# Second expert pass: eight places for gathered rows, a ring of four V tiles, gate loads of eight expert tiles

## What was changed

The number of places for gathered rows, `SLOTS`, goes from 12 to 8: two batches of four in place of three. The ring of V tiles `v_raw` goes from two to four, and a load of the gate matrix brings the gates of eight expert tiles in place of four, still in a ring of two.

```diff
-SLOTS = 12
+SLOTS = 8
@@ experts_stage
-    RU, RV, RG, EG = us.SIZE, 2, 2, 4
+    RU, RV, RG, EG = us.SIZE, 4, 2, 8
```

## The program it belongs to

```python
def block(hb):
    ...
    e = i1 * N_KEYS + i2
    gate = jax.nn.softmax(cv, -1)
    act = jax.nn.gelu(jnp.einsum('td,thkd->thk', hb, lp['peer_u'][e]).astype(jnp.float32))
    return jnp.einsum('thk,thkd->td', (gate * act).astype(hb.dtype), lp['peer_v'][e])
```

## The kernel as it stood

| what | before |
|---|---|
| median time | 2784.13 us |
| profiled execution, its own time | 2798.72 us |
| its span | 2796.9 us |
| mean granted TensorE clock | 0.939 |
| TensorE busy, of the span | 91% |
| VectorE, ScalarE, GpSimd busy, of the span | 53%, 38%, 29% |
| ScalarE `v_hi<-v_raw`, one | 1.06 us |
| `v_raw`, `u_raw`, `gate_matrix` loads, each | 512 KB |
| GpSimd waiting for the mixing (L2631 <- L2685), 1580 to 2690 us | 74.2 us, 41 times |

### One profiled run, no edit

How to read it: one execution, slowest core, us unless ns; L and a number is a source line. 1 busy time by engine, 2 the same in 40 slices (tenths; PEclk the granted TensorE clock), 3 DMA queues, 4 the chain that set the end, 5 groups by cost and what they waited for, 6 DMA issues and landing times. The chain is left out here.

```text
span 2796.9 us, 52287 instructions
## 1 busy us (share of the span) xinstructions
PE 2546.8 (91%) x20574; PEld 2154.5 (77%) x20574; DVE 1495.4 (53%) x3931; ACT 1053.0 (38%) x1851; POOL 813.7 (29%) x782
## 2 busy tenths in 40 slices
PE   7986887898965998799999989799999999999999
PEld 6985874786544987799999989677777777777768
DVE  3356444313754323448999976455555555555544
ACT  2123111213632120224444468544444444444442
POOL 0000000000000000001110188577767776777720
PEclk8997996897885999999999999899999999999999
DMA  3210000622202212135566646899999999999951
GB/s 116 83 43 22 4 5 17 191 86 65 74 14 83 76 53 68 61 98 183 184 188 185 191 151 219 299 369 373 353 358 346 361 364 358 346 355 356 364 207 44
DMA packets 208077, 511.28 MB, mean 183 GB/s; under 512 B 31970, under 2 KB 100322, under 8 KB 206370
## 3 DMA queue, kind: packets, MB, share of 16 engines
q1 hardware_dynamic: 151522, 340.04, 35.9%
q0 software_dynamic: 56320, 167.98, 16.0%
HBM read 463.49 MB, written 48.56 MB: 183 GB/s over the span
## 5 line engine op out<-in xcount | busy, mean ns | idle before, releaser
L2368 POOL TENSOR_TENSOR wide<-wide,sif 128x2048 f32<-128x2048 f32 (+1 forms) x10 | 52.7, 5268 | 1564.1 <-DVE wide L2484 1564.1
L2631 POOL DMA_INDIRECT dots<-dots,place x320 | 318.8, 996 | 182.1 <-issue 84.8
L2635 POOL DMA_INDIRECT v_row<-in_peer_v,expert x320 | 320.7, 1002 | 97.5 <-issue 97.5
L2233 PE MATMUL ps<-h_hi,u_hi 128*128 128x320 f32 x1024 | 321.4, 314 | 11.1 <-DVE u_lo L2390 11.1
L2233 PE MATMUL ps<-h_lo,u_hi 128*128 128x320 f32 x1024 | 317.7, 310 | 0.0
L2233 PE MATMUL ps<-h_hi,u_lo 128*128 128x320 f32 x1024 | 317.6, 310 | 0.0
L2657 PE MATMUL ps<-h_hi,u_hi 128*128 128x256 f32 x1024 | 298.6, 292 | 11.3 <-DVE u_lo L2766 11.3
L2657 PE MATMUL ps<-h_lo,u_hi 128*128 128x256 f32 x1024 | 290.7, 284 | 0.0
L2657 PE MATMUL ps<-h_hi,u_lo 128*128 128x256 f32 x1024 | 290.3, 283 | 0.0
L2774 DVE TENSOR_TENSOR v_lo<-v_raw,v_hi 128x256 fp32r<-128x256 f32 x512 | 183.5, 421 | 174.2 <-ACT v_hi L2715 174.2
L2657 PEld LDWEIGHTS ps<-h_hi,u_hi 128*128 128x128 f32 x1024 | 195.8, 191 | 84.8 <-issue 68.2
(11 more groups left out here) (497 smaller groups left out, 5319.3 us busy)
## 6 DMA issues: line engine op xcount, KB each, us to landing
u_raw<-in_peer_u SPq DMA_DIRECT2D x256, 512.0 KB, 7.1
v_raw<-in_peer_v SPq DMA_DIRECT2D x128, 512.0 KB
dots<-dots SPq DMA_DIRECT2D x128, 160.0 KB, 1.8
g<-gate_matrix SPq DMA_DIRECT2D x32, 512.0 KB, 9.1
wt<-in_w_in SPq DMA_DIRECT2D x24, 512.0 KB, 3.6
pages<-in_cmp_pages SPq DMA_DIRECT2D x64, 128.0 KB, 2.0
kv_pages<-in_sel_pages SPq DMA_DIRECT2D x64, 128.0 KB, 2.0
wt<-in_w_zg SPq DMA_DIRECT2D x16, 512.0 KB, 3.5
```

Of the source, the lines that this page charges most:

```text
L2233: mm = nc.tensor.matmul(k.bank(j % 2, TX), lhs, r[:, c, TD:T], start=c == 0 and p == 0, stop=c == KD - 1 and p == 2)
L2368: nc.gpsimd.tensor_tensor(hot4, hot4, which, ALU.mult).then_inc(numbered, 1)
L2631: nc.gpsimd.indirect_dma_start(dots[:, s:s + 1], None, dots_flat, bass.IndirectOffsetOnAxis(f.place[:, s:s + 1], 0)).then_inc(d_got[s % SL ...
L2635: nc.gpsimd.indirect_dma_start(v_row(s), None, v_rows, bass.IndirectOffsetOnAxis(f.expert[:, s:s + 1], 0)).then_inc(v_got[s % SLOTS], 16)
```

## Expected

The prediction took TensorE, full in the second expert pass, as the bound. Eight places make a 22.4 us refill loop against 21.0 us for three steps, 5.6 us lost eight times: 2784 + 45 = 2829 us, range 2795 to 2880.

## Measured

Change in run time: +3.4%.

The changed kernel takes 2882.53 us (median of four runs, 2868.78 to 2890.93) against 2785.77 us before (2783.57 to 2794.07): a ratio of 1.0337, 95% interval 1.0284 to 1.039, so it is slower by some 97 us.

A forecast was written before the change was run, and what follows sets the result against it.

The forecast's parts named there:

- GpSimd's issues in the loop: Refill loop: issue starts 0.3 us behind the mixing; eight issues some 1.25 us apart, last dots leaving 7.5 us after the first.
- TensorE is full before, so deeper rings bring nothing: Second expert pass: TensorE busy 100.00 us of 100, so deeper V and gate rings can remove no wait.
- The start loses some 3 us: Start of the stage: two V tiles and twice the gates more load before the first step, costing an estimated 3 us.
- The loop is 22.4 us: Gather refill with eight places: mixing, issue, landing of dots, gelu and gating up to the next-but-one batch's mixing take 22.4 us.
- Four of five distances are 21.0 us and lack 1.4 us, 5.6 us in sixteen steps: Mixing of b to b+2: three steps give 21.0 us, four links of five lack 1.4 us; eight times 5.6 us, 45 us.
- A late gelu also holds up the rounding for the main product: ScalarE during mixing: a late gelu delays its rounding for the main product, which may add to the loss; no size given.
- Transfers that crowd less may take from it: DMA during mixing: less crowded transfers may reduce the loss; no size given.
- The strongest way to the other side: Gathers: rows land in under 6 us, the loop fits three steps, time 2782 us; chance of within 0.2% was 0.13.

## Looking back

### Why the prediction was right in mechanism and wrong in size

The main cause of the slowdown is the refill loop of the gathers. With eight places a batch of four tokens may be gathered only once the batch two before it has been mixed, and issue, landing, gelu, gating and mixing then take longer than the three steps in which TensorE comes back for it. Eight places alone, with the small V and gate rings, took 2893.78 us against 2785.79 us before; ten places took 2792.01 us, at a ratio of 1.0002 (0.9986 to 1.0019). Twelve places, with only the dots gathered as late as eight places allow, took 2882.16 us, so it is the late gather and not the number of places. With the dots of the changed kernel gathered one batch earlier it still took 2872.1 us: there the rows bind, whose last one landed 8.3 us after its issue where TensorE waited for it. The direction, the place and the mechanism were forecast; the size wasn't. Forecast were 2829 us (2795 to 2880), measured 2882.53 us: 97 us of loss in place of 45, and the range was missed by 2.5 us. What failed are terms of the sum: GpSimd's issues in the loop were put too short (7.8 us, measured 8.5 to 9.5), and the lower clock behind gaps (15 us) was not in it at all.

- "TensorE is full before, so deeper rings bring nothing": held as far as it was tried. TensorE was busy 896.68 of 897 us, and with ten places the gate loads of eight tiles changed nothing (2790.44 against 2792.01 us). Four V tiles beside ten places were not tried.
- "The start loses some 3 us": the right kind, too small. From the first gathered row's issue to the first mixing passed 17.0 us before and 23.3 us after. With eight places but small rings it was 17.1 us, with ten places and large gate loads 17.9 us, so it takes the ring of four V tiles, alone or together with the large gate loads: four V loads now stand in the queue ahead of the first gates, and VectorE's first wait for gates is 9.0 us in place of 2.4 us (4.4 us with the large gate loads alone).
- "The loop is 22.4 us" (5.0 of mixing, 0.3 to the first issue, 7.5 to the last dots' issue, 6.6 to their landing, 3 to the mixing): the step that failed first. Five batches take eight steps, so a batch stands first to fifth in a pattern that repeats. Means over batches 5 to 75 from the timelines of the two profiled executions, in us:

| batch b in the pattern | b to b+2, before | after | mixing of b | to first issue | to last dots' issue | to gelu | to mixing of b+2 |
|---|---|---|---|---|---|---|---|
| first | 21.54 | 23.68 | 5.02 | 0.30 | 8.49 | 6.91 | 2.95 |
| second | 21.54 | 24.64 | 5.25 | 1.88 | 7.64 | 7.07 | 2.81 |
| third | 21.54 | 24.53 | 5.02 | 0.30 | 8.41 | 6.14 | 4.65 |
| fourth (four steps) | 27.16 | 27.85 | 5.54 | 0.97 | 7.92 | 7.40 | 6.02 |
| fifth | 21.54 | 22.99 | 5.02 | 0.41 | 8.05 | 6.71 | 2.80 |

Behind the first, second and fifth the mixing follows the gelu by 2.8 to 3.0 us, as forecast, so these are the loop itself: 23.7, 24.6 and 23.0 us. The term that was put too short is GpSimd's. It was reckoned from an unhurried batch: 7.8 us from the end of a mixing to the last dots' issue, measured 8.8, 9.5 and 8.5 us. The second batch is mixed one step behind the first, and GpSimd is then still issuing for the first; and a gather issue took 1.08 us (dots) and 1.04 us (rows) on average in place of 1.00 us. From that issue to the gelu it took 6.7 to 7.1 us in place of 6.6. Behind the third the mixing follows the gelu by 4.65 us, and TensorE waited there in only 5 of 14 cases: it comes late by itself, put back by the batch in between, for which it waited in all 14 cases.

- "Four of five distances are 21.0 us and lack 1.4 us, 5.6 us in sixteen steps": the first of these numbers was wrong too, the other way. It came from a mean step, and the three-step distance before was 21.54 us. With it the forecast's own loop lacks 0.9 us, and the sum gives some 28 us, an estimate, in place of 45. So that the forecast came as near as it did is in part luck. Measured: the four grew by 2.1, 3.1, 3.0 and 1.5 us, 2.4 on average, and the distance of four steps by 0.7 us, 4 x 2.4 + 0.7 = 10.3 us in sixteen steps, eight times, 82 us; the mixing did take 81 us more. Some 2.5 of the 10.3 us, an estimate from the table (4.65 less 2.8 of the third, and the 0.7 of the fourth), are not a batch's own loop but the lateness of the batch in between, which the sum left out.
- Not in the sum at all: the clock. 15 of those 81 us are not gaps but work at a lower clock. The windows view of the changed kernel shows one case:

```profile
2256.00:2260.00 4.00, 3.05 (x22) 2.58 (x18) 0.00 (x0) 0.00 (x0) 2.83 (x3) 1.00 0.99 358
2260.00:2264.00 4.00, 1.00 (x8) 0.10 (x8) 2.56 (x9) 3.54 (x7) 3.00 (x4) 0.95 0.74 246
2264.00:2268.00 4.00, 4.00 (x21) 3.58 (x18) 2.76 (x8) 1.95 (x5) 2.80 (x2) 0.62 0.86 285
2268.00:2272.00 4.00, 4.00 (x26) 2.52 (x25) 1.82 (x6) 2.87 (x6) 1.88 (x2) 1.00 0.92 339
...
2264.00:2267.00 3.00, 3.00 (x17) 2.75 (x14) 2.39 (x7) 1.16 (x2) 2.69 (x2) 0.50 0.82 257
```

The columns are the stretch, its length, the busy time of TensorE's matmuls and weight loads, VectorE, ScalarE and GpSimd, the granted clock, the DMA share and GB/s. TensorE works 1.00 of the 4 us from 2260 us on: it waits 3.95 us for the gated dots of one batch. In the next 4 us, in which it is busy throughout, the mean granted clock is 0.62, and for the first 3 of them it is 0.50, which is the 1.2 GHz level; then it is full again, 2.4 GHz. By the Trainium skill, "TensorE: Matmul & The Clock Gate", section "What's actually happening", the clock has just these two levels and falls to the lower one after idling; the trace agrees, with 0.50 behind the wait of 3.95 us. At another batch the eight mixing matmuls took 1.89 us behind a wait of 2.65 us, and 1.04 us in the kernel before.

The budget closes in the two profiled executions: 81 us more of mixing and 6 us more at the start, less 17 us in the stages before it, whose program is unchanged, and 1 us behind it, give the 70 us between their spans. The medians lie 97 us apart, since the profiled execution of the kernel before was 13 us slower than its median and that of the kernel after 14 us faster. Why the unchanged stages differ by 17 us between two executions is not shown.

Two side remarks of the forecast and its way to the other side:

- "A late gelu also holds up the rounding for the main product": it does, VectorE's splitting of V (`v_lo`) waited 399 us for ScalarE's rounding (`v_hi`) in place of 167 us (between 1800 and 2680 us), but TensorE's own waits on the main product's operands were 0.5 us in all while it mixed. The price was paid at the mixing, where TensorE waited 63 us for the gated dots.
- "Transfers that crowd less may take from it": they did not. The DMA share fell from 0.96 to 0.89 and a row still landed in 7.6 us. The Trainium skill, "DMA: Bandwidth & Descriptors", section "Anatomy of one DMA — SWDGE (gpsimd) path", puts a transfer that GpSimd issues at 2.0 us plus its bytes at 436 GB/s, for 512 KB an estimate of 3.2 us. The trace disagrees: these gathers took 7.6 us, more than twice that, beside the other loads, and the measured number decides.
- The strongest way to the other side, rows that land in under 6 us so that the loop fits, fell with it.

What stays open: whether the deeper rings give anything back once the loop binds. With eight places the kernel with them took 2882.53 us and without them 2893.78 us, but the intervals of the ratios, 1.0284 to 1.039 and 1.0367 to 1.0423, overlap; in the one profiled execution of each the mixing took 978 and 1009 us.

### What to carry to other kernels

Turn the number of buffers of a ring into time before giving one away: from the moment a place comes free, through issue, landing and every instruction in between, to the end of its use, against the time until it is wanted. Take the spacing that the schedule really has (here three steps, not the mean of 3.2) and remember that interleaved chains delay each other on the engines they share, here first on GpSimd, which issues for both. A ring needn't be a multiple of the batch: two more places took half of a batch's issues out of the loop, and the time was back (ratio 1.0002, 0.9986 to 1.0019). And a wait on a helper engine proves nothing by itself: 183 us of ScalarE's waits for dots were free at ten places, while at eight places the same kind of wait, 362 us, showed at TensorE.

### What the runs showed of the hardware that was not expected

The median landing time of a gather of rows hardly moved between these kernels: 7.6 us at a DMA share of 0.96, 7.6 us at 0.89, 8.0 us at 0.96 with ten places, 7.1 us at 0.90 with the dots gathered earlier. Small gaps of TensorE cost more than their length: 66 us of gaps came with 15 us of slower work, and behind one gap of 3.95 us the granted clock was 0.50 for at least 3 us.
